# Half-array matmuls in place of zero-padded keys, in the indexer and the attention heads of a two-layer fused kernel

**Profile.** The page is one execution under the profiler, slowest core; times in us unless marked ns, Lnnn a source line. Parts: engine busy times, 40 slices in busy tenths (PEclk is TensorE's granted clock), DMA queues, the critical chain, the costliest instruction groups (busy, mean ns, idle before and its releaser), DMA issues.

```text
span 1574.0 us, 34940 instructions
## 1 busy us (share of the span) xinstructions
PE 1539.1 (98%) x14121; PEld 1469.0 (93%) x14121; DVE 1123.7 (71%) x2301; ACT 884.4 (56%) x1961; POOL 373.0 (24%) x438
## 2 busy tenths in 40 slices
PE   7999999988999999999999999999999999999998
PEld 6987898978999999997899999999999999999998
DVE  4777677666688866665789986777866667786663
ACT  6665554644376654455576665445455555554544
POOL 4232122422333323000423334103202210040021
PEclk9999799989899999899899999999999999999999
DMA  6422030333375556253456676645445665554552
GB/s 206 130 83 82 15 109 29 96 94 108 120 220 170 179 163 187 88 158 91 121 154 200 189 223 199 203 159 161 148 148 167 196 210 179 157 158 141 151 179 87
DMA packets 65024, 230.60 MB, mean 147 GB/s; under 512 B 7312, under 2 KB 9488, under 8 KB 64864
## 3 DMA queue, kind: packets, MB, share of 16 engines
q1 hardware_dynamic: 60080, 218.20, 44.8%
q0 software_dynamic: 4208, 9.17, 2.0%
q10 hardware_dynamic: 576, 1.00, 0.2%
HBM read 223.11 MB, written 5.24 MB: 145 GB/s over the span
## 4 chain that ended last, share of the span: by engine, by line
PE 87%; DVE 5%; ACT 3%; issue 3%; POOL 1%; DMA 0%; SPq 0%; ACTq 0%; POOLq 0%; DVEq 0%
PE ps L703 84%; PE ps L707 3%; DVE arena L2419 1%; ACT splitH L1815 1%; ACT arena L1820 1%; DVE splitL L2411 1%; ACT L1820 1%; DVE mixT L2416 1%; DVE mixT L2419 1%; POOL sq L3233 0%; DMA arena<-x 0%; ACT sq L1820 0%; DVE arena L2416 0%; POOL splitL L3228 0%; DVE arena L2427 0%
## 5 line engine op out<-in xcount | busy, mean ns | idle before, releaser
L2411 DVE TENSOR_TENSOR splitL<-ring,splitH 128x512 fp32r<-128x512 f32 x767 | 569.9, 771 | 178.7 <-ACT splitH L1815 169.9
L703 PE MATMUL ps<-aH,splitH 128*128 128x256 f32 (+2 forms) x2232 | 663.2, 298 | 5.9 <-ACT aH L1820 2.9
L703 PE MATMUL ps<-aH,splitL 128*128 128x256 f32 (+2 forms) x2232 | 639.0, 287 | 0.0
L703 PE MATMUL ps<-aL,splitH 128*128 128x256 f32 (+2 forms) x2232 | 624.6, 286 | 0.0
L1815 ACT ACTIVATE splitH<-ring 128x512 fp32r<-128x512 f32 x824 | 481.5, 623 | 118.2 <-PE ps L703 103.5
L703 PEld LDWEIGHTS ps<-aH,splitH 128*128 128x128 f32 x2232 | 428.3, 192 | 14.0 <-issue 4.4
L703 PEld LDWEIGHTS ps<-aH,splitL 128*128 128x128 f32 x2232 | 428.6, 192 | 0.1
L703 PEld LDWEIGHTS ps<-aL,splitH 128*128 128x128 f32 x2232 | 419.9, 190 | 0.9
L703 PE MATMUL ps<-arenaR,splitH 128*128 128x256 f32 (+2 forms) x1856 | 349.3, 288 | 1.2 <-ACT arena L1820 1.1
L703 PEld LDWEIGHTS ps<-arenaR,splitH 128*128 128x128 f32 x1856 | 289.5, 190 | 2.7 <-ACT arena L1820 1.5
L703 PE MATMUL ps<-arenaR,splitL 128*128 128x256 f32 (+2 forms) x928 | 264.3, 285 | 0.0
(11 more groups left out here) (208 smaller groups left out, 1333.3 us busy)
## 6 DMA issues: line engine op xcount, KB each, us to landing
ring<-wst SPq DMA_DIRECT2D x412, 512.0 KB, 3.9
mem_scratch<-arenaR POOLq DMA_DIRECT2D x16, 128.0 KB, 4.0
arenaR<-mem_scratch POOLq DMA_DIRECT2D x4, 512.0 KB, 8.3
rel_scratch<-arena POOLq DMA_DIRECT2D x8, 255.5 KB, 4.5
arena<-x SPq DMA_DIRECT2D x2, 512.0 KB, 5.0
arena<-mem POOLq DMA_DIRECT2D x2, 512.0 KB, 4.4
arena<-rel_scratch POOLq DMA_DIRECT2D x1, 1024.0 KB, 9.4
cst_sb<-cst SPq DMA_DIRECT2D x1, 515.0 KB, 7.8
```

The costliest lines, as they stand in the source:

```text
L703: return pe.matmul(out, lhsT, rhs, start=start, stop=stop)
L2411: dve.tensor_tensor(lo, raw, hi.bitcast(F32), ALU.subtract).then_inc(*inc(("lo_dve", q)))
```

**Starting point.**

| | before |
|---|---|
| time, median of 3 runs | 1575.78 us (1570.85 to 1578.13) |
| profiled execution: time / span | 1575.78 us / 1574.0 us |
| mean granted TensorE clock | 0.966 |
| TensorE matmul busy | 1539.1 us (98%) |
| VectorE busy | 1123.7 us (71%) |
| ScalarE busy | 884.4 us (56%) |
| GpSimd busy | 373.0 us (24%) |
| chain that ended last, share by engine | PE 87%, DVE 5%, ACT 3% |

**Computes.**

```python
# per layer, N = 256 tokens, 8 indexer heads and 8 attention heads of width 64
sc = einsum('qhd,sd->qhs', iq, ik)              # one key ik (64 wide) for all 8 indexer heads
index_score = einsum('qhs,qh->qs', relu(sc), iw * IDX_W_SCALE)
index_score = where(admissible, index_score, NEG)
_, idx = top_k(index_score, 64)
logits = einsum('qhd,qkhd->qhk', q, k[idx]) * ATTN_SCALE + bias
p = softmax(where(valid, logits, NEG))
out = einsum('qhk,qkhd->qhd', p, v[idx])
```

**Change tried.** The keys are stored once, without zeros: `ikT` (128 x 256, the key twice, since its weights are loaded twice) and `akT` (two heads to a tile, like the queries). `half(ap, h)` picks partitions 0 to 63 or 64 to 127, and each product of the indexer and each logit product contracts over the 64 partitions of its head. Per layer these are 16 matmuls of the indexer and 16 of the heads. Each key tile leaves PSUM in one copy of 128 partitions in place of two of 64; the GpSimd memsets and the waits on them are gone; the tile of the keys moves to another address.

```diff
-        ikz = al(2, N)
+        ikT = al(N)
         aqT = al(4, N)
+        akT = al(4, N)
-        akz = al(4, 2, N, at=m2 + 8 * N)
-        assert m2 + 16 * N <= YB
+        assert m2 + 8 * N <= YB
...
-                        w.wait_ge("zero")
-                        mm(psum[b][:, 0:Wd], iqT[:, h // 2, x * 128:(x + 1) * 128], ikz[:, h % 2, 0:Wd]).then_inc(*inc(("ix", l, x, h)))
+                        mm(psum[b][:, 0:Wd], half(iqT, h)[:, h // 2, x * 128:(x + 1) * 128],
+                           half(ikT, h)[:, 0:Wd]).then_inc(*inc(("ix", l, x, h)))
...
-                    w.wait_ge("zero")
-                    mm(psum[b][:, 0:Wd], aqT[:, h // 2, x * 128:(x + 1) * 128], akz[:, h // 2, h % 2, 0:Wd]).then_inc(*inc(("lg", l, x, h)))
+                    mm(psum[b][:, 0:Wd], half(aqT, h)[:, h // 2, x * 128:(x + 1) * 128],
+                       half(akT, h)[:, h // 2, 0:Wd]).then_inc(*inc(("lg", l, x, h)))
...
-                                if name == "ak":
-                                    b = ps(name + str(l), m)
-                                    w.wait_ge("zero")
-                                    a(dst[0:64, m, 0, :], b[0:64, 0:N], ACT.Copy)
-                                    a(dst[64:128, m, 1, :], b[64:128, 0:N], ACT.Copy).then_inc(*inc((name + "a", l, m)))
-                                else:
-                                    a(dst[:, m, :], ps(...)[:, 0:N], ...)
+                                a(dst[:, m, :], ps(...)[:, 0:N], ...)
...
-                                if name == "ak":
-                                    w.wait_ge("zero")
-                                    cp(dst[0:64, m, 0, :], ps(tile, m)[0:64, 0:N])
-                                    cp(dst[64:128, m, 1, :], ps(tile, m)[64:128, 0:N]).then_inc(*inc((name + "d", l, m)))
...
-                w.wait_ge("zero")
-                cp(ikz[0:64, 0, :], ps("ik", l)[0:64, 0:N])
-                cp(ikz[64:128, 1, :], ps("ik", l)[64:128, 0:N]).then_inc(*inc(("ik", l)))
+                cp(ikT, ps("ik", l)[:, 0:N]).then_inc(*inc(("ik", l)))
...
-                    w.wait_ge("mL", 0, 7)
-                    pool.memset(ikz, 0.0)
-                    pool.memset(akz, 0.0).then_inc(*inc(("zero",)))
```

More of the change, by code:

```diff
@@ L2272, in four_ @@
                                 w.wait_ge("tile", name if name[-1] in "01" else name + str(l), m)
-                                if name == "ak":
-                                    b = ps(name + str(l), m)
-                                    w.wait_ge("zero")
-                                    a(dst[0:64, m, 0, :], b[0:64, 0:N], ACT.Copy)
-                                    a(dst[64:128, m, 1, :], b[64:128, 0:N], ACT.Copy).then_inc(*inc((name + "a", l, m)))
-                                else:
-                                    a(dst[:, m, :], ps(name if name[-1] in "01" else name + str(l), m)[:, 0:N], ACT.Tanh if gated else ACT.Copy,
-                                      scale=0.5 if gated else 1.0).then_inc(*inc((name.rstrip("01") + "a", l, m)))
+                                a(dst[:, m, :], ps(name if name[-1] in "01" else name + str(l), m)[:, 0:N], ACT.Tanh if gated else ACT.Copy,
+                                  scale=0.5 if gated else 1.0).then_inc(*inc((name.rstrip("01") + "a", l, m)))
                             yield
@@ L2306, in second @@
                 yield from four_("aq", aqT)
-                yield from four_("ak", akz)
+                yield from four_("ak", akT)
                 yield from tokens("av", avt)
@@ L3055, in four_ @@
                                 w.wait_ge("tile", tile, m)
-                                if name == "ak":
-                                    w.wait_ge("zero")
-                                    cp(dst[0:64, m, 0, :], ps(tile, m)[0:64, 0:N])
-                                    cp(dst[64:128, m, 1, :], ps(tile, m)[64:128, 0:N]).then_inc(*inc((name + "d", l, m)))
-                                else:
-                                    cp(dst[:, m, :], ps(tile, m)[:, 0:N]).then_inc(*inc((name.rstrip("01") + "d", l, m)))
+                                cp(dst[:, m, :], ps(tile, m)[:, 0:N]).then_inc(*inc((name.rstrip("01") + "d", l, m)))
                             yield
```

**Estimate beforehand.** TensorE was taken to bound the second block. 64 excursions at 0.20 us gave 12.8 us, cut to 11 us for sharing, with nothing for copies or memsets: 1575.8 + 11 = 1587 us, range 1577 to 1597 us.

**Outcome.** The edit cost 1.3% of the run time.

| | before | after |
|---|---|---|
| median time of 4 runs | 1573.74 us (1570.85 to 1578.13) | 1595.64 us (1593.54 to 1597.98) |
| profiled execution: span | 1574.0 us | 1595.6 us |
| mean granted TensorE clock | 0.966 | 0.969 |
| first matmul of the memory values, early in the second block | 996.73 us | 993.28 us |
| from there to the end ("second stretch") | 577.3 us | 602.3 us |

The change makes the kernel slower: ratio 1.0134, 95% interval 1.0104 to 1.0163, some 21.9 us. The two programs have the same TensorE instructions in the same order up to their first touched matmul, which starts 29 us behind the start of the second stretch in both. The profiled run of the changed kernel even reached that stretch 3.4 us earlier. All of the loss, 25.0 us in these two runs, lies in the second stretch.

What follows compares the result with a forecast made beforehand.

Steps and rivals of the forecast that it cites:

- that term: TensorE, second block: each excursion to a smaller height costs 0.20 us more; 64 x 0.20 = 12.8 us as the bound.
- allowance for sharing: TensorE: some of the 64 excursions stand next to each other and share one, so 11 us in place of 12.8.
- the clock would stay at 1.00: TensorE: granted clock expected to stay at 1.00, as dense matmuls fill the time around each half-height matmul.
- The copies: VectorE: six of twelve half-height copies go, about 2.5 us; ScalarE saves less; counted as nothing because VectorE has slack.
- The way out named in the forecast: TensorE: neighbouring heads' half-height matmuls overlap on the array's two halves, so 1575 us; chance of within 0.5% was 0.35.

**Why the forecast had the right direction and half the size.**

**What the forecast said.** TensorE bounds the second block; the copies and memsets saved lie beside its path; the 64 products that now contract over 64 partitions stream the same columns as before but leave the full-height form, at 0.20 us for each excursion (leaving that form and coming back to it); some share an excursion; in all 11 us, so 1587 us in a range of 1577 to 1597 us. Measured were 1595.64 us against 1573.74, a loss of 21.9 us (ratio 1.0134, 1.0104 to 1.0163): inside the range, at its upper end. That it lay inside is due to the width of the range: the sum had half of the price.

**The main cause of the loss is the change of height between neighbouring matmuls on TensorE.** With the 64 products cut to half height and nothing else changed, order of instructions included, the stretch from the first matmul of the memory values, early in the second block, to the end took 597.2 us in place of 577.3: 20.0 us of the 25.0 that the full change lost there. The whole kernel took 1588.84 us, 1.0104 (1.0062 to 1.0145) of the kernel before. With all other parts of the change and full-height products the kernel took 1572.74 us, 1.0011 (0.9988 to 1.0033) of the kernel before.

**The price is per excursion, not per product.** Between dense matmuls a half-height product costs 0.39 us more than a full-height one: 1.05 us from the dense matmul ahead to the second one behind, against 0.67 us. At full height its weights are loaded under the matmul ahead of it; at half height the load starts 0.20 us after that matmul has started, together with the product. The load for the dense matmul behind follows 0.03 us after the product's loads at full height, and 0.33 us after them at half height. Issuing each half-height product twice in a row added 20.2 us, and each full-height product twice 20.8 us: the second product pays for its columns alone. The Trainium skill (TensorEngine Tiling (Array Packing), Key Properties) says that a change of tiling mode drains the engine; the pauses in the weight loads at both ends agree.

**The step that failed is the size of that term.** The 0.20 us came from two places in the trace before: two transposes over 8 partitions took the dense stream 0.65 us from the matmul ahead to the second behind, two over 128 partitions 0.45 us, and the forecast took the difference. But the transposes over 128 partitions spend time on their own columns: the dense stream alone would have needed two steps of 0.12 us, so they cost 0.21 us of the 0.45. The small transposes stream 8 columns each, against 128, so their excursion cost nearly all of 0.65 - 2 x 0.12 = 0.41 us, close to the 0.39 us of a half-height product, though they are a form of their own, 8 partitions by 8 columns. Both start 0.21 us behind the dense matmul ahead of them. A comparison with transposes that do more work of their own hid half of the price. With the order of before, the 32 products that stand alone between dense matmuls cost 0.39 us more each, 12.4 us in all; the 24 directly behind a matmul of 64 columns cost 0.33 to 0.34 us, 8.0 us in all; the four pairs cost 0.3 us together. These 20.8 us, read from the starts, account for the 20.0 us by which the stretch grew. The forecast's allowance for sharing, from 64 to 55 excursions, was near the 60 counted.

**A term was left out: the new order.** The forecast counted nothing for a change in the woven order. The scheduler weaves by a model of each instruction, and in that model a half-height matmul is another instruction than a full-height one; the missing copies and memsets change the order as well. At full height, but in the order of the changed kernel, the same stretch took 582.6 us, 5.3 us more than before, and TensorE waited 4.1 us in it for VectorE and ScalarE, once for 1.4 us, where the kernel before has no such wait. That kernel as a whole took 1577.96 us, 1.0036 (1.0006 to 1.0065) of the kernel before. In the changed kernel itself the order shows as two waits of 1.3 us together and a granted clock of 0.69 over the 5 us behind them; what makes up the rest of the 5 us is not shown. The forecast that the clock would stay at 1.00 held outside this dip and the end, where the clock is lower in both kernels (0.81 over the last 14 us of the kernel before).

**The copies were judged rightly.** Twelve half-height copies on VectorE of 5.1 us became six of 2.5 us, and the run with the copies saved and full-height products shows no gain: TensorE, not VectorE, set the end.

**The way out named in the forecast exists, but seldom applies.** It said that the time would not grow if products of neighbouring heads overlapped on the two halves of the array. The trace of the changed kernel has four such pairs in 64 products. In one, two products of 128 columns, all four records (two products of two passes each) stand between 1067.60 and 1068.02:

```profile
1067.39 0.28 PE L703 MATMUL ps<-aH,splitL 128*128 128x256 f32 x1
1067.60 0.49 PE L703 MATMUL ps<-arena 64*128 64x128 f32 x4
1068.02 0.39 PE L703 MATMUL ps<-aH,splitH 128*128 128x256 f32 x1
1068.24 0.28 PE L703 MATMUL ps<-aL,splitH 128*128 128x256 f32 x1
```

From 1067.39 to 1068.24 are 0.85 us, as much as an excursion of one product of 128 columns took in the same trace (median 0.845 us over 16, by the starts). The second product of the pair was free. The Trainium skill (TensorEngine Tiling (Array Packing), Key Properties) says that different tiles can work in parallel; this pair agrees. Free is not yet a gain over the kernel before: in the order of before, a pair of 128 columns took 0.86 us at half height against 0.68 us for the same two products at full height, and a pair of 256 columns 1.06 against 1.09 us. An estimate from these four pairs, for an order with 16 pairs of either size, is 16 x 0.18 - 16 x 0.03, some 2 us more than before. Such an order was not tried.

**What to carry to other kernels.**

A matmul over half of the partitions is not half a matmul: amid full-height work it streamed as long as the full one here and paid 0.33 to 0.39 us for going in and out, so zeros that keep a small contraction at full height can be the faster form. Look at PEld and at the distance between starts, not at PE busy, which read 40.00 of 40 us with and without the loss. When a price is read as a difference of two places in a trace, subtract from each what its own columns take before comparing them.

**What was not expected of the hardware.**

- The excursion costs the same for products of 128 and of 256 columns. With only the height changed, the way from the dense matmul ahead to the second one behind grew from 0.46 to 0.85 us for 128 columns (16 products), and from 0.90 to 1.29 us for 256 columns between dense matmuls of 512 (12 products), in the median: 0.39 us for both. Directly behind a matmul of 64 columns it was 0.33 us (12 products of 128 columns) and 0.34 us (12 of 256); why it is less there is open.
- With the same TensorE work, all that lies ahead of the first matmul of the memory values took between 983.6 and 1000.1 us in the profiled runs, a spread of 16.5 us, almost as much as the effect. The mean granted clock in it read 0.97 in the shortest and 0.95 in the longest of them. Comparing the stretch behind that matmul alone took this out.
